# A 32-row form for an expert with few tokens beside one with many

## The edit

A form Q is added: 32 rows on four column groups for all columns, with no first piece, that is, the rest of R or M alone, from row 0. It is taken for an expert of at most 32 tokens whose partner has over 128 (bodies QM and MQ). The tree of branches gets two tests, and the places of the results follow the new form.

```diff
-FORMS = {"S": (64, None), "R": (64, 64), "F": (P, None), "M": (P, P)}
-MIXES = ("SS", "SR", "SF", "SM", "RS", "FS", "MS", "FF", "MM")
-SMALL, WIDE = 64, 96
+FORMS = {"Q": (None, 0), "S": (64, None), "R": (64, 64), "F": (P, None), "M": (P, P)}
+MIXES = ("SS", "SR", "SF", "SM", "QM", "RS", "FS", "MS", "MQ", "FF", "MM")
+TINY, SMALL, WIDE = 32, 64, 96
...
-                test("second_wide", second > P, "SM", "toSF")
+                test("second_wide", second > P, "second_most", "toSF")
                 leaf("SF")
+                test("second_most", first > TINY, "SM", "toQM")
+                leaf("QM")
...
-                test("first_wide", first > P, "MS", "toFS")
+                test("first_wide", first > P, "first_most", "toFS")
                 leaf("FS")
-                test("both_over", first > P, "MM", "second_most")
-                test("second_most", second > P, "MM", "toFF")
+                test("first_most", second > TINY, "MS", "toMQ")
+                leaf("MQ")
+                test("both_over", first > P, "MM", "both_wide")
+                test("both_wide", second > P, "MM", "toFF")
...
+                few = tiny.rearrange("p (a b) -> p a b", b=2)
+                many = most.rearrange("p (a b) -> p a b", b=2)
                 V.tensor_scalar(wide, tokens, float(WIDE), None, ALU.is_gt)
+                V.tensor_scalar(tiny, tokens, float(TINY), None, ALU.is_le)
+                V.tensor_scalar(most, tokens, float(P), None, ALU.is_gt)
                 link(V.tensor_scalar(left, tokens, float(SMALL), None, ALU.is_gt))
                 for b in range(2):
+                    V.tensor_tensor(few[:, :, b], few[:, :, b], many[:, :, 1 - b], ALU.mult)
                     last = V.tensor_tensor(pairs[:, :, b], over[:, :, 0], over[:, :, 1], ALU.mult)
                 link(last)
                 link(V.tensor_tensor(wide, wide, far_b, ALU.max))
-                V.tensor_scalar(base, wide, 64.0, 64.0, ALU.mult, ALU.add)
-                link(V.tensor_tensor(of_wide, tokens, wide, ALU.mult))
+                V.tensor_tensor(base, wide, tiny, ALU.subtract)
+                link(V.tensor_tensor(of_small, wide, tiny, ALU.max))
+                V.tensor_scalar(base, base, 64.0, 64.0, ALU.mult, ALU.add)
+                V.tensor_tensor(of_wide, tokens, wide, ALU.mult)
+                link(V.tensor_tensor(of_small, tokens, of_small, ALU.mult))
                 V.tensor_tensor(left, tokens, base, ALU.subtract)
-                link(V.tensor_tensor(of_small, tokens, of_wide, ALU.subtract))
+                link(V.tensor_tensor(of_small, tokens, of_small, ALU.subtract))
```

More of the change, by code:

```diff
@@ L344, in build @@
         tokens = tail[:, col:col + 8]
[L345 to L348, removed]
+        wide, of_wide, of_small, base, left, far_b, tiny, most = (tail[:, col + 8 * i:col + 8 * i + 8] for i in range(1, 9))
+        far = tail[:, col + 72:col + 112].rearrange("p (i n) -> p i n", i=5)
+        at_f = tail[:, col + 112:col + 152].rearrange("p (i n) -> p i n", i=5)
+        place_i = tail[:, col + 152:col + 232].bitcast(I32).rearrange("p (a i n) -> p a i n", a=2, i=5)
         rt = tail[:, 1728:2048]
```

## What the kernel has to compute

```python
def moe_swiglu(h, w_router, b_router, w_in, w_out):      # h: 288 x 1024
    logits = jnp.einsum('btd,de->bte', h, w_router) + b_router
    top_v, top_i = lax.top_k(logits, 2)
    gates = jax.nn.softmax(top_v, axis=-1)
    dense_gate = jnp.sum(jax.nn.one_hot(top_i, 8) * gates[..., None], axis=-2)
    for e in range(8):                                   # w_in: 1024 x 7168, w_out: 3584 x 1024
        out = out + dense_gate[..., e:e + 1] * swiglu(h, w_in[e], w_out[e])
```

## Baseline

| | us |
|---|---|
| median of 3 runs (1883.37 to 1890.38) | 1887.49 |
| the profiled execution | 1893.65 |
| its span | 1892.0 |
| TensorE (PE) busy in the span | 1702.0 (90%) |
| VectorE (DVE) busy | 379.2 (20%) |
| ScalarE (ACT) busy | 291.1 (15%) |

### One profiled run, no edit

One profiled execution on the slowest core, in us unless ns is written; L12 is line 12 of the kernel. 1 busy time (PEld: TensorE's weight loads), 2 busy tenths in 40 slices (PEclk: granted clock), 3 DMA queues, 4 the chain that ended last, 5 costly groups with the idle time before them and its releaser, 6 DMA issues.

```text
span 1892.0 us, 29174 instructions
## 1 busy us (share of the span) xinstructions
PE 1702.0 (90%) x12600; PEld 1035.2 (55%) x12600; DVE 379.2 (20%) x1037; ACT 291.1 (15%) x769; POOL 110.0 (6%) x159
## 2 busy tenths in 40 slices
PE   5998988999999998996999998999999999977772
PEld 3556666667777754776454434555335663444321
DVE  2134332240000032735211101111001110111102
ACT  2223332330000021733100000000000000000002
POOL 1013120000000001001100001000010000100002
PEclk9999997999999998897999999999999999999996
DMA  9545777684434477343899999888789999999992
GB/s 346 186 145 168 278 280 255 223 266 135 133 106 122 150 269 209 153 178 139 296 383 390 385 389 327 318 316 346 278 316 343 386 394 408 392 387 387 399 397 94
DMA packets 258926, 523.65 MB, mean 277 GB/s; under 512 B 9098, under 2 KB 67642, under 8 KB 258658
## 3 DMA queue, kind: packets, MB, share of 16 engines
q1 hardware_dynamic: 248402, 496.66, 72.8%
q0 software_dynamic: 10384, 24.94, 3.8%
HBM read 505.99 MB, written 21.11 MB: 279 GB/s over the span
## 4 chain that ended last, share of the span: by engine, by line
PE 77%; DMA 14%; DVE 3%; SPq 2%; issue 2%; ACT 2%; POOL 0%; POOLq 0%; DVEq 0%
PE ps L1379 22%; PE ps L1417 11%; PE ps L1274 9%; PE ps L857 8%; DMA big<-in_w_moe_in 6%; PE ps L917 3%; PE ps L1386 3%; DMA big<-in_w_ada 3%; DMA big<-in_w_moe_out 3%; PE ps L1295 2%; PE ps L1420 2%; PE ps L823 1%; DMA work<-in_w_moe_out 1%; PE ps L1019 1%; PE ps L1397 1%
## 5 line engine op out<-in xcount | busy, mean ns | idle before, releaser
L1379 PE MATMUL ps<-big 128*64 128x256 f32 (+1 forms) x1344 | 233.9, 428 | 25.8 <-DMA big<-in_w_moe_in 13.1
L1379 PE MATMUL ps<-big,work 128*64 128x256 f32 (+1 forms) x1344 | 229.1, 420 | 19.8 <-DMA big<-in_w_moe_in 18.6
L1379 PEld LDWEIGHTS ps<-big 128*64 128x64 f32 (+1 forms) x1344 | 123.4, 150 | 123.0 <-issue 73.3
L1379 PEld LDWEIGHTS ps<-big,work 128*64 128x64 f32 (+1 forms) x1344 | 121.3, 147 | 115.9 <-issue 57.1
L1417 PE MATMUL ps<-big,z 128*64 128x512 f32 (+1 forms) x592 | 168.4, 600 | 14.4 <-DMA big<-in_w_moe_out 14.4
L1274 PE MATMUL ps<-work,big 128*128 128x288 f32 x704 | 172.8, 409 | 2.7 <-ACT work L1543 2.7
L1274 PEld LDWEIGHTS ps<-work,big 128*128 128x128 f32 x704 | 134.7, 192 | 40.3 <-issue 3.0
L1543 ACT ACTIVATE gqkv<-ps 128x640 f32<-128x640 f32 (+1 forms) x70 | 43.2, 618 | 583.0 <-PE ps L1379 413.4
L1417 PEld LDWEIGHTS ps<-big,z 128*64 128x64 f32 (+1 forms) x592 | 55.4, 149 | 111.8 <-issue 89.0
L1543 ACT ACTIVATE z<-ps 128x512 f32<-128x512 f32 (+5 forms) x103 | 44.0, 439 | 398.1 <-PE ps L1274 159.9
L2452 DVE TENSOR_TENSOR mod<-ps,gqkv 128x640 f32<-128x640 f32 x56 | 46.2, 825 | 271.4 <-PE ps L1379 183.9
(11 more groups left out here) (367 smaller groups left out, 1712.8 us busy)
## 6 DMA issues: line engine op xcount, KB each, us to landing
big<-in_w_moe_in SPq DMA_DIRECT2D x98, 2048.0 KB, 11.9
big<-in_w_moe_out SPq DMA_DIRECT2D x49, 2048.0 KB, 19.0
big<-in_w_ada SPq DMA_DIRECT2D x24, 2048.0 KB, 9.7
work<-in_w_moe_in SPq DMA_DIRECT2D x14, 2048.0 KB, 13.1
big<-in_w_ffd_in SPq DMA_DIRECT2D x22, 1024.0 KB, 7.8
work<-in_w_moe_out SPq DMA_DIRECT2D x7, 2048.0 KB, 13.6
big<-in_w_ffd_out SPq DMA_DIRECT2D x8, 1408.0 KB, 7.1
big<-in_cache_b_k SPq DMA_DIRECT2D x4, 2048.0 KB, 7.9
```

Source lines behind the costliest of these rows:

```text
L1379: last = mm(ps[main * i:main * i + main, c0:c0 + c], h[:, k, 0:main], w[:, k, c * i:c * i + c], start=(k == 0), stop=(k == KD - 1))
```

## Measured

Change in run time: -1.5%.

The median fell from 1885.53 us (1883.37 to 1890.38) to 1860.32 us (1849.14 to 1862.05): a ratio of 0.985, 95% interval 0.9806 to 0.9895. The profiled execution took 1862.05 us, its span is 1860.4 us, 31.6 less than before.

A forecast was written before the change was run, and what follows sets the result against it. TensorE was taken to bound the changed pair; 24, 7.6 and 2.6 us less make 34 us together, about 2 us for branches leaves net 32 us: 1856 us, from 1848 to 1867.

The forecast's parts named there:

- net gain of 32 us: Whole kernel: 34 us less TensorE work, against about 2 us for two more branches.
- The main cause: Pair with the third expert: TensorE is busy in all of a slice, weights come at 322 GB/s, so its saving moves everything behind forward.
- That the form would be taken at all: Third expert: 0.07 MB of tokens at 4 KB a row means some 17 tokens, so at most 32.
- The input part: Small expert's input weights: 448 instructions of 128x256 (51 us) become 896 of 128x128 (27.4 us), 24 us less.
- The output part: Small expert's output: 112 instructions of 128x512 (25.6 us) become 224 of 128x256 (18 us), 7.6 us less.
- The transposes: Turning the activations back: one transpose instead of two in each of seven steps, 14 instructions, 2.6 us less.
- The choice of the body: Ahead of the pair: waits of 5.9 and 3.6 us, two branches apart, so two more branches cost about 2 us.
- That the weights would allow it: Four input chunks of 2.1 MB used in about 22 us, 378 GB/s, just below 387; a few us may be lost.

## Looking back

### Why the prediction was right

The prediction was 1856 us, from 1848 to 1867, by a net gain of 32 us. The measured median is 1860.32 us, 25 us below the kernel before, and 1856.09 when timed again; the profiled executions differ by 31.6 us.

**The main cause.** In the second pair of experts TensorE was the limit, busy in all of a slice of 25 us, and the change gives it less to do there. From the large expert's first matmul to the end of the pair, 272.9 us became 238.2. With the new form never taken, but its whole program in place, the kernel took 1886.72 us, a ratio of 0.9994 (0.9973 to 1.0016) to the kernel before, and the pair its old time. So the gain comes with the form; the rest of the program is worth 0.3% at most, either way.

**That the form would be taken at all** was read from 0.07 MB of token rows, some 17 tokens. It was right: the pair's 64-row instructions are gone from the trace.

**The input part** was put at 24 us less. It was right: a chunk of the small expert fell from 3.60 to 1.87 us, and 14 chunks make 24.2. The Trainium skill's page "TensorEngine Tiling (Array Packing)", in its overview, gives up to two times where a dimension is at most 64, and up to four where it is at most 32. The trace agrees with the step between the two: 1.9 times.

**The output part** was put at 7.6 us less, and gave 12.3 (seven times 3.58 less 1.84). With the old form put back in the output part alone the stretch behind the large expert's first matmul took 12.4 us more. The price was read from the wrong neighbour: the large expert's own 32-row part runs in groups of 8 instructions between full-width ones, 7.7 us for 96 or 0.080 each. The new form runs 32 in a row, 1.84 us or 0.058 each.

**The transposes** were put at 2.6 us less. In the count of the trace a transpose is one instruction, not two like a matmul, so seven fell away and not fourteen (line 1397 has 28 in the pair where it had 42, and line 1399 has 14 where it had 7); between the starts of neighbouring instructions a step gained about 0.1 us from it (0.27 to 0.17 us from the transpose to the large up chunk), 0.7 us in all.

**The choice of the body** was put at 2 us for two more branches. This is the term that was most mis-sized, and by its reason too. The prediction took the difference between the wait ahead of this pair, 5.9 us, and that ahead of the next, 3.6, as the price of two branches. But the next pair (64 rows beside 64 rows and a rest) is chosen by three tests and a plain branch, this one by four tests: one test apart. Nor do tests set the price. TensorE's waits for issue grew from 9.5 to 15.7 us, and came back within 0.3 us per wait in a second trace. One more test alone, with the old body behind it, left the wait at 5.96 us where it had been 5.86, and that of the changed kernel was 6.16 and 5.92 in its two traces. The Trainium skill's page "Advanced Engine Details and Errata", under control flow timing, gives about 108 ns for a compare and branch; the 0.1 us is of that size, but no larger than what one program's wait varies by. Ahead of the third pair the wait was 3.68 us behind the old body and 5.32 behind the new one, with the same tests.

What was shown is that the way through the tree costs about 10 us: with the tests of this pair left out and a straight branch to the new body both waits are gone from its start, and the kernel took 1844.94 us, 11.2 below the changed kernel beside it. That the cost is the fetch of code is what the rows point to. In the 4.2 us wait of the changed kernel, 1142.35 to 1146.58 us, the queue of instructions moves one packet:

```profile
q8 instruction: 1, 0.02, 1.6%
```

The same holds in its second trace, and from the end of the first pair to the large expert's first matmul there are three such packets. With the straight branch there is none in that stretch, in either trace; the last one before it moves while the first pair still runs. With only the output part of a body rewritten, the waits moved from 6.2, 4.2 and 5.3 us to 6.1, 0.4 and 10.1. The Trainium skill's page "Runtime: NRT & Kernel Launch", under instruction fetch mechanics, says that code comes in blocks of 16 KiB, and that a taken branch to a block that is not at hand stops the engine until it is fetched. The packets agree with the size (0.02 MB each). Left open is whether the straight branch escapes by having no tests or by where its body lies, since the code of the tests is gone too; how the first wait divides between reading the two counts, the tests and the fetch; and whether a block ends behind the twelfth instruction of the new body.

**The clock adds to it.** After the first pair TensorE stood 10.4 of 11.5 us, with twelve instructions between, and the next 116 took 6.25 us, where 64 take 1.9 at a granted clock of 1.00. The granted clock was 0.54 over these 116, and 0.50 in the slice below: the lower of its two levels, 1.2 GHz instead of 2.4. With the straight branch TensorE stood 1.5 us, the clock stayed at 1.00, and 128 instructions took 3.7 us. First a stretch of the changed kernel, then one with the straight branch (PE, PEld, DVE, ACT, POOL; then PEclk, DMA share, GB/s):

```profile
1147.50:1150.00 2.50, 2.50 (x53) 2.30 (x49) 0.00 (x0) 0.17 (x1) 0.00 (x0) 0.50 0.05 12
...
1135.00:1140.00 5.00, 5.00 (x110) 3.63 (x102) 0.82 (x1) 0.70 (x1) 3.35 (x4) 1.00 1.04 392
```

The kernel before had its clock fall here too, behind its one wait of 5.9 us, but for less time: the stretch from 1125 to 1150 us had 0.86 there, and 0.77 after the change. From the end of the first pair to the large expert's first matmul this makes 17.65 us with the tree and 5.1 with the straight branch, 15.3 in the kernel before. So the first step gained nothing: it lost 2.4 us where every other gained 3.7.

**The sum, corrected.** TensorE's work fell by 38 us (24.2 in the input chunks, 12.3 in the output chunks, 1.5 in the transposes and beside them), where 34 was predicted. The starts of two pairs gave back 7.7 us: the 6.1 us by which the first step fell short, and 1.6 us more ahead of the third pair; 2 was predicted. That leaves 30.3, where the trace has 30.7 from the end of the first pair to the start of the third. So the mechanism was right, but that the net of 32 us came so near is luck: the work was put 4 us too low and the price of the start nearly 6 us too low, and the two errors nearly cancel.

**That the weights would allow it** was right, and only just. Four input chunks take 22.3 us, as put, and the rate in the input part is 380 GB/s, of the 387 at which they come in the last pair; TensorE has no wait for weights in this pair. When the large expert's 32-row part was left out as well, the pair became 52 us shorter (47 of work, 5 of the wait inside the body) and the kernel only about 27, in one execution: the weights came at 385 GB/s and more, and TensorE waited for them in the pairs that follow. About half of what that saved in the pair was lost behind it.

### What to carry to other kernels

Find the stretch where the engine, and not the transfer, is the limit, and price a narrower form by its neighbours in the same trace; but by neighbours that run in the same order, for short groups between wide instructions cost more each than a long run of them. Where a pair starts with a choice among bodies, read the wait ahead of the first instruction and any wait shortly behind it, and the granted clock behind them: here the price did not follow the number of tests, but the way through the tree, most likely by the code that had to be fetched. When a stretch has been made nearly as fast as its weights come, part of the next saving in it is given back later.

### What the runs showed of the hardware that was not expected

A test more in the tree went with 0.1 us more of waiting, no more than one program's wait varies by, but the way through the whole tree with about 9: 260.8 us against 251.6, with a straight branch and no tests, from the end of the first pair to the start of the third. A wait falls into the middle of a body too, after 12 of 128 equal instructions, with one packet of the instruction queue in it, and comes back there in a second trace. TensorE's granted clock was 0.50 behind these waits, so that 116 instructions took 6.25 us where 128 took 3.7 without them.

The executions differ mostly ahead of the second pair: the first pair ended at 1136.7 and 1129.1 us in the two traces with the old form, and between 1127.2 and 1140.5 in those with the new one, while the second pair repeats within about 0.4 us for one program. A difference of a few us has to be read from the stretch, and not from the time of one execution.
